# Hybrid S5 block on 8 cores: rotation tables moved from VectorE to GpSimd, four output-map steps moved between the power tables

## The chip, the cores and the metric

The kernel runs as one program on all 8 cores of a Trainium2 chip. Each core computes 256 of the 2048 positions and no core talks to another. The metric is the device time of the slowest core in microseconds (us). One core has five engines with their own instruction streams: TensorE (PE, matmuls; its weight loads are listed as PEld), VectorE (DVE), ScalarE (ACT), GpSimd (POOL) and SyncE (SP), which here only issues DMAs. The streams are ordered against each other by semaphores alone.

## The reference

One layer of a hybrid block, for x of 1 x 2048 x 1024 and a conditioning vector c:

```
mod = silu(c) @ w_ada + b_ada            -> shift, scale, gate, twice
h = RMSNorm(x) * (1 + sc1) + sh1;  z = h @ w_in = [u | p]
u: S5 diagonal complex SSM (32 groups of 16 channels, 64 states)
   state_t = Lambda_bar * state_(t-1) + B_bar u_t
   y = Re(C state_t) + D u_t;  gelu;  @ w_glu;  val * sigmoid(gate)
p: mean of a trailing window (2/4/8/16) minus the token, @ w_pool, scaled
x = x + gt1 * ([y_ssm | y_pool] @ w_out)
gated MLP with causal depthwise conv (width 3), gate gt2, residual; RMSNorm
```

## The kernel before

All matmuls are made of fp32r parts (high and low half), so that each weight tile passes through ScalarE (high part) and VectorE or GpSimd (low part). The program on each core has these stages; times are those of the profile.

**u tiles (about 25 to 181 us).** 16 tiles of 128 chunks' positions are projected by TensorE (`u_tile`). Between their matmuls TensorE also transposes the power tables of the SSM (`flip_powers(r)`, 16 rounds), which VectorE makes two groups at a time in three rotating buffers `t_buf`: `powers_parts(r)` is two products, `powers_sum(r)` their sum. ScalarE copies each transposed round into the table `e` (`e_copy`). The order of VectorE's work in the loop over r is written out by hand in the table `behind`: after round r come entries such as `x_low` (low part of the next x tile, without which TensorE cannot finish the tile), `window_start`/`window_end` (the norm of finished tiles), and `u_out` (a finished tile out of PSUM). VectorE also builds the input map `it` before that loop.

**Scores (181 to 198 us).** TensorE multiplies `e` and `u` into PSUM; VectorE multiplies those by the input map (L1166, L1167) and sums: that is the state at the start of the core's own positions. `st_red` counts it; `flip_mm` counts transposes of u that follow on TensorE.

**State and response (198 to 245 us).** The own 256 positions are 32 chunks of 8. Two things are needed. (1) A scan over chunks: `states` gives each chunk's contribution, `state_columns` transposes it, ScalarE copies it to `z_copy`, `turn` swaps its real and imaginary halves, VectorE multiplies by the rotation tables `s_cos` and `s_sin` (made by doubling in `rotations`, five levels), scans (L1242), and turns back with `back`. (2) The response within a chunk: `response` multiplies the output map `cl` (`out_maps` on VectorE, `channel_map` on GpSimd, 9 steps between them) with the input map, ScalarE copies it to `kern`, `diagonal_in` adds the D term (`kern_done`), and SP spreads `kern` by 32 small DMAs into the Toeplitz matrices `t_mat` (semaphores `ld_tm`, one for each 8 DMAs). `y_within(r)` uses `t_mat`, `y_from_state(r)` uses the scanned states.

**Around it.** `mac_sums` on TensorE form the modulation sums from `mod_raw` tiles, 512 KB each, in five slots: SP's `load_mac(n)` for n of 5 or more waits for `mac_pe` of n-4, so that the eighth and ninth load follow the third and fourth sum. SP's order after the scores is w_pool (waits `flip_mm`), x_own (waits `st_red`), `load_mac` 0 to 8, the 32 DMAs of `t_mat` (wait `tm_zero` and `kern_done`), four `load_unit` (GLU weights), `load_mac` 9 to 12. ScalarE makes the high part of the first GLU weight between its first and second GELU; `part_columns(1)` (gt1) follows the second GELU, and TensorE's last `y_within(7)` waits for it (`part_out`). GpSimd makes the multi-scale window sums (`pool_sum`, semaphore `pooled`) and then the low parts of the GLU weights.

Of the kernel before, what the change touches and what calls it, by code (L numbers as in the profile page):

```python
# [33 lines left out]
CH = 8  # L34
# [89 lines left out]
def build(nc, I):  # L124
# [36 lines left out]
    c_in = [at(f"c_in{i}", 33.125 + 2 * i, [P, G, H]) for i in range(2)]  # L161
    ut = at("ut", 15, [P, G, NC])

    def col(name, i=0, n=1):
# [19 lines left out]
    tb = [at(f"t_buf{i}", o, [P, 2, TROW]) for i, o in enumerate((93.25, 95.3125, 135.25))]  # L184
# [71 lines left out]
    ang_ready, sin_ready, pow_ready, w_ready, tab_ready, it_ready, cl_ready = (sem(n) for n in (  # L256
        "ang_ready", "sin_ready", "pow_ready", "w_ready", "tab_ready", "it_ready", "cl_ready"))
# [17 lines left out]
        "up_g", "up_v", "conv_r", "silu_r", "hid_f", "hid_hi", "hid_lo", "down_mm", "fin_r", "f_sq", "f_mm", "out_r"))  # L275
    fin_g, cl_rest, diag_r, spread_mm = sem("fin_g"), sem("cl_rest"), sem("diag_r"), sem("spread_mm")
# [29 lines left out]
    DIAG_LEVEL = 3  # L306
# [19 lines left out]
    def _(sp):  # L326
# [64 lines left out]
        for n in range(9, NTILE):  # L391
            load_x(n)

# [32 lines left out]
        sp.wait_ge(cl_ready, CH + 1 - CL_DVE)  # L426
# [17 lines left out]
    def _(act):  # L444
# [95 lines left out]
        def part_rows(i):  # L540

            act.wait_ge(*((mac_pe, KD * i) if i else (ada_sh, KD)))
            if i == 1:
                act.wait_ge(cl_ready, CH + 1 - CL_DVE)
# [82 lines left out]
        e_copy(15)  # L627

# [96 lines left out]
    def _(pool):  # L725
# [26 lines left out]
        def scaled_sum(out, gs, a0, a1_, by0, by1):  # L752

            L(TT(out, a0[:, gs], by0.unsqueeze(2).to_broadcast([P, G // 2, H]), ALU.mult))
            L(TT(map_tmp[:], a1_[:, gs], by1.unsqueeze(2).to_broadcast([P, G // 2, H]), ALU.mult))
            return TT(out, out, map_tmp[:], ALU.add)

        def channel_map(out, n, piped, a, x, y, ready):

            parts, order = {}, []  # L760

            def spare(t):

                return out[:, :, n - 1 - (piped - 1 - t) % 2, :]

            def products(t):
                TT(out[:, :, t, :], a[0][:], x(t).unsqueeze(2).to_broadcast([P, G, H]), ALU.mult)  # L767
                if t >= 2:
                    pool.wait_ge(ready, t - 1)
                parts[t] = mark(TT(spare(t), a[1][:], y(t).unsqueeze(2).to_broadcast([P, G, H]), ALU.mult))  # L770

            def step(t):
                order.append(t)
                if t == 0:
                    products(0)
                if t + 1 < piped:
                    products(t + 1)
                if t < piped:
                    need(parts[t])
                    TT(out[:, :, t, :], out[:, :, t, :], spare(t), ALU.add).then_inc(ready, 1)  # L780
                else:
                    pool.wait_ge(ready, len(order) - 1)
                    for i in range(2):
                        gs = slice(i * G // 2, (i + 1) * G // 2)
                        last = scaled_sum(out[:, gs, t, :], gs, *a, x(t)[:, gs], y(t)[:, gs])
                        if i == 0:
                            L(last)
                    last.then_inc(ready, 1)

            return step  # L790


        out_step = channel_map(cl, CH + 1, CH - CL_DVE, c_in, lambda t: x9[:, t], lambda t: y9[:, t], cl_ready)
# [1039 lines left out]
```

## Time and profile before

| | |
|---|---|
| time, median of 3 runs | 542.54 us (541.99 to 542.83) |
| the profiled execution | 541.91 us |
| its span, slowest core (core 1) | 540.3 us |
| spans of cores 0 to 7 | 532.0, 540.3, 530.0, 538.1, 529.1, 539.0, 537.1, 528.0 |
| PE, DVE, ACT, POOL busy | 472.7 (87%), 347.2 (64%), 218.8 (40%), 84.3 (16%) |
| DVE busy 147.8 to 178.65 us | 26.45 of 30.85 us |
| POOL busy before 180 us | nearly nothing after the start |

The span runs from the first to the last instruction of the core, and the time is 1.6 us more than it. Times in the text are us from the start of core 1's span. Busy shares are averages over stages with different limits, so a stage is read from its waits, not from them.

### The profile page before, as it was taken

How to read it: one execution, taken by the hardware profiler on the slowest of the kernel's cores; microseconds unless marked ns; L12 is line 12 of the kernel's file. 1: busy time of each engine (PE TensorE's matmuls, PEld its weight loads, DVE VectorE, ACT ScalarE, POOL GpSimd, SP SyncE). 2: the span in 40 equal slices, each digit the busy share in tenths (PEclk: the TensorE clock that was granted, in tenths of full speed). 3: DMA queues.
4: the chain of work that ended last, by engine and by line, in shares of the span. 5: the costliest groups of instructions: out<-in, count | busy, mean ns of one | idle time of the engine just before them, and what ended most of it. 6: DMA issues, size and time to landing. Idle time of an engine off the chain costs nothing.

```text
span 540.3 us, 10309 instructions; the slowest of 8 cores (528.0 to 540.3 us)
## 1 busy us (share of the span) xinstructions
PE 472.7 (87%) x3510; PEld 400.7 (74%) x3510; DVE 347.2 (64%) x731; ACT 218.8 (40%) x363; POOL 84.3 (16%) x85
## 2 busy tenths in 40 slices
PE   3699989569999897497969985799999999999994
PEld 0266747349777883276739775799999999999993
DVE  4877366589689799960300128777878766776753
ACT  1452554731565132113622443453443444444443
POOL 2000000000000698403663670000000000000000
PEclk9879999979999998868888996899999999999995
DMA  8996531221210819537786841187777666665502
GB/s 211 307 333 204 175 118 40 54 86 58 75 44 7 191 47 281 158 60 204 265 235 235 292 136 39 47 273 235 232 266 240 196 195 192 193 179 176 158 2 78
DMA packets 28579, 87.97 MB, mean 163 GB/s; under 512 B 6832, under 2 KB 7984, under 8 KB 28016
## 3 DMA queue, kind: packets, MB, share of 16 engines
q1 hardware_dynamic: 27952, 86.79, 53.0%
q8 instruction: 29, 0.48, 0.3%
q10 hardware_dynamic: 576, 0.52, 0.3%
q14 instruction: 22, 0.18, 0.1%
HBM read 82.98 MB, written 1.05 MB: 155 GB/s over the span
## 4 chain that ended last, share of the span: by engine, by line
PE 67%; DVE 13%; issue 5%; DMA 5%; SPq 4%; ACT 4%; DVEq 1%; ACTq 0%
PE bank L1737 12%; PE bank L1332 10%; PE bank L1334 10%; PE bank L1333 10%; PE bank L1438 4%; SPq L419 4%; PE bank L1439 4%; PE bank L1445 3%; PE bank L1536 3%; PE bank L1342 2%; DMA mod_raw<-w_adr 2%; PE bank L1385 2%; DMA x_raw<-xu 1%; DMA w_raw<-units 1%; PE bank L1413 1%
## 5 line engine op out<-in xcount | busy, mean ns | idle before, releaser
L505 ACT CAST w_h<-w_raw 128x1024 fp32r<-128x1024 f32 x82 | 84.8, 1048 | 67.9 <-PE bank L1334 50.0
L1332 PE MATMUL bank<-h_h,w_h 128*128 128x258 f32 (+1 forms) x352 | 100.3, 285 | 8.6 <-DVE h_l L1276 8.6
L1334 PE MATMUL bank<-h_h,w_l 128*128 128x258 f32 (+1 forms) x352 | 99.7, 283 | 0.0
L1333 PE MATMUL bank<-h_l,w_h 128*128 128x258 f32 (+1 forms) x352 | 99.7, 283 | 0.0
L1020 DVE TENSOR_TENSOR w_l<-w_raw,w_h 128x1024 fp32r<-128x1024 f32 x66 | 79.8, 1222 | 21.0 <-ACT w_h L505 20.9
L1332 PEld LDWEIGHTS bank<-h_h,w_h 128*128 128x128 f32 x352 | 67.4, 191 | 9.4 <-issue 9.4
L1333 PEld LDWEIGHTS bank<-h_l,w_h 128*128 128x128 f32 x352 | 67.5, 192 | 0.0
L1334 PEld LDWEIGHTS bank<-h_h,w_l 128*128 128x128 f32 x352 | 67.2, 191 | 0.0
L1438 PE MATMUL bank<-wu_h,x_h 128*128 128x512 f32 x120 | 52.4, 437 | 10.2 <-ACT x_h L449 10.2
L1737 PE MATMUL bank<-hid_h,w_h 128*128 128x256 f32 x176 | 50.5, 287 | 2.4 <-DVE w_l L1020 2.4
L1737 PE MATMUL bank<-hid_h,w_l 128*128 128x256 f32 x176 | 50.5, 287 | 0.0
L1737 PE MATMUL bank<-hid_l,w_h 128*128 128x256 f32 x176 | 50.4, 287 | 0.0
L1439 PE MATMUL bank<-wu_l,x_h 128*128 128x512 f32 x120 | 47.9, 400 | 0.0
L750 POOL TENSOR_TENSOR w_l<-w_raw,w_h 128x1024 fp32r<-128x1024 f32 x16 | 37.8, 2374 | 42.1 <-ACT w_h L505 42.1
L1438 PEld LDWEIGHTS bank<-wu_h,x_h 128*128 128x128 f32 x120 | 23.0, 191 | 20.2 <-issue 16.9
L1737 PEld LDWEIGHTS bank<-hid_h,w_h 128*128 128x128 f32 x176 | 34.5, 196 | 2.6 <-issue 2.6
L1737 PEld LDWEIGHTS bank<-hid_l,w_h 128*128 128x128 f32 x176 | 34.4, 196 | 0.0
L1737 PEld LDWEIGHTS bank<-hid_h,w_l 128*128 128x128 f32 x176 | 34.4, 195 | 0.0
L1445 PE MATMUL bank<-wu_h,x_l 128*128 128x512 f32 x120 | 31.8, 400 | 1.4 <-DVE x_l L929 1.4
L767 POOL TENSOR_TENSOR cl<-c_in,x 128x512 f32<-128x512 f32 x4 | 4.2, 1055 | 175.3 <-PE bank L1497 175.3
L1445 PEld LDWEIGHTS bank<-wu_h,x_l 128*128 128x128 f32 x120 | 21.9, 188 | 6.8 <-issue 2.5
L1439 PEld LDWEIGHTS bank<-wu_l,x_h 128*128 128x128 f32 x120 | 23.1, 192 | 3.2
(317 smaller groups left out, 920.3 us busy)
## 6 DMA issues: line engine op xcount, KB each, us to landing
w_raw<-units SPq DMA_DIRECT2D x82, 512.0 KB, 4.8
mod_raw<-w_adr SPq DMA_DIRECT2D x24, 512.0 KB, 10.2
ada<-w_adr SPq DMA_DIRECT2D x16, 512.0 KB, 10.9
x_raw<-xu SPq DMA_DIRECT2D x16, 512.0 KB, 6.1
mod_raw<-w_ada SPq DMA_DIRECT2D x8, 512.0 KB, 5.8
x_own<-xo SPq DMA_DIRECT2D x2, 1120.0 KB, 9.3
wu_raw<-wu SPq DMA_DIRECT2D x4, 512.0 KB, 18.4
it_swapped<-it SPq DMA_DIRECT2D x4, 512.0 KB, 7.3
```

Of the source, the lines that this page charges most:

```text
L419: sp.dma_start(tm[s * H:(s + 1) * H, gs, s * H:], kern[rows, :, 0:P - s * H]).then_inc(ld_tm[q], 16)
L505: A.copy(wh[u % NH][:], raw[u % NR][:]).then_inc(ring_hi, 1)
L750: TT(wl[u % NH][:], raw[u % NR][:], wh[u % NH][:].bitcast(F32), ALU.subtract).then_inc(ring_lo_p, 1)
L1020: TT(wl[u % NH][:], raw[u % NR][:], wh[u % NH][:].bitcast(F32), ALU.subtract).then_inc(ring_lo_d, 1)
L1332: T.matmul(out, sh, mh, start=first, stop=False)
L1333: T.matmul(out, sh, ml, start=False, stop=False)
L1334: return T.matmul(out, sl, mh, start=False, stop=last)
L1438: T.matmul(o, xh[n % 2][:, k], wuh[:, k], start=k == 0, stop=False)
L1439: T.matmul(o, xh[n % 2][:, k], wul[:, k], start=False, stop=False)
L1445: last = T.matmul(o, xl[n % 2][:, k], wuh[:, k], start=False, stop=k == KD - 1)
L1536: last = T.matmul(ps[r % 4][:, g % 4 * P:(g % 4 + 1) * P], ee[:, h, g, :], us[:, h, g, :], start=h == 0, stop=h == 1)
L1737: last = T.matmul(o, s[u % NH][:, ks], m[j % 2][:], start=j == 0 and k % 2 == 0 and n == 0, stop=j == NF - 1 and n == 2, skip_group_check= ...
```

## The change

1. **Rotations on GpSimd.** `rotations` (2 copies and 5 levels of 6 operations) leaves VectorE and stands on GpSimd as the first work after the transposes, signalled by `rot_ready`.
2. **Output map.** GpSimd's four piped steps of `cl` go to VectorE, into the powers loop (`early_map`, after rounds 4, 6, 7 and 8), from a copy of C loaded early (`c_in0`, on SP between the loads of x tiles 11 and 12, behind `p_mm`). GpSimd keeps the last step (`cl_last`). The third `t_buf` moves to other memory, and `e_copy(12)` waits for the four steps.
3. **`diagonal`** (4 small operations) moves on VectorE from after the output maps to after powers round 15. `diagonal_in` moves from between rotation levels to after the decay table.
4. **Zeroing `t_mat`** moves from GpSimd to ScalarE (one operation of 4096 columns after `e_copy(15)`).
5. **Window sums** on GpSimd wait for `x_ready` of 2, the end of the scan.
6. **TensorE**: `response` stands ahead of `state_columns` and `turn`, the first four `mac_sums` behind them; `back(0)` ahead of the other four sums, `back(1)` ahead of the first `y_from_state`.

```diff
+            if n == 11:
+                sp.wait_ge(p_mm, 4)
+                for i in range(2):
+                    sp.dma_start(c_in0[i][:], I["ssm"][:, 2 + i]).then_inc(ld_c0, 16)
...
+            if r == 12:
+                act.wait_ge(cl_first, CH - CL_DVE)
...
+        act.wait_ge(u_mm, NTILE)
+        A.activation(tm[:].rearrange("p g n -> p (g n)"), ones[:, 0:1].to_broadcast([P, G * P]), ACT.Copy, scale=0.0).then_inc(tm_zero, 1)
...
+        pool.wait_ge(t_flip, 16)
+        pool.wait_ge(sq_row, NTILE)
+        pool.wait_ge(u_mm, NTILE)
+        Q.tensor_copy(ec[:, :, 0], cs[:, DOUBLE[0]])
+        L(Q.tensor_copy(es[:, :, 0], sn[:, DOUBLE[0]]))
+        for lev in range(len(DOUBLE)):
+            rotations(lev, turn_tmp)
...
-        pool.wait_ge(cl_ready, CH + 1 - CL_DVE)
...
+        pool.wait_ge(x_ready, 2)
         pool.wait_ge(pt_ready, 1)
...
-        behind = {1: [(x_low, 11)], 3: [(x_low, 12)], 5: [(window_start, 8, 12)], 6: [(window_end, 8, 12, 4), (u_out, 8), (x_low, 13)],
...
+        behind = {1: [(x_low, 11)], 3: [(x_low, 12)], 4: [(early_map, 0)], 5: [(window_start, 8, 12)],
+                  6: [(window_end, 8, 12, 4), (u_out, 8), (x_low, 13), (early_map, 1)],
+                  7: [(u_out, 9), (early_map, 2)], 8: [(u_out, 10), (early_map, 3)], 9: [(x_low, 14), (u_out, 11)], 11: [(window_start, 12, 14)],
+                  12: [(window_end, 12, 14, 5), (x_low, 15), (u_out, 12)], 13: [(u_out, 13)], 15: [(diagonal,)]}
...
         out_maps()
-        diagonal()
-        dve.wait_ge(t_ready, 16)
-        V.tensor_copy(ec[:, :, 0], cs[:, DOUBLE[0]])
-        L(V.tensor_copy(es[:, :, 0], sn[:, DOUBLE[0]]))
-        for lev in range(len(DOUBLE)):
-            rotations(lev, turn_tmp)
-            if lev == DIAG_LEVEL:
-                diagonal_in()
+        dve.wait_ge(rot_ready, 2)
         V.memset(decay[:, :, 0:1], 0.0)
         V.tensor_copy(decay[:, :, 1:], rad8[:].unsqueeze(2).to_broadcast([P, G, NST]))
+        diagonal_in()
...
-        state_columns(0)
-        state_columns(1)
-        mac_sums(range(0, 4))
-        turn(0)
-        turn(1)
-        pe.wait_ge(cl_ready, CH - CL_DVE)
+        pe.wait_ge(cl_first, CH - CL_DVE)
         pe.wait_ge(cl_rest, CL_DVE)
         for r in range(8):
             response(r)
+        state_columns(0)
+        state_columns(1)
+        turn(0)
+        turn(1)
+        mac_sums(range(0, 4))
+        pe.wait_ge(kern_ev, 2)
+        back(0)
         mac_sums(range(4, 8))
```

On VectorE, in the powers loop: `t_buf` and `t_tmp` rows are a round of powers, `stat` rows the norm, `x_l` the low part of an x tile, `u<-bank` a `u_out`. Before, from round 5's sum to round 7:

```order
L1014 TENSOR_TENSOR t_buf_119<-t_buf_119,t_tmp_121 128x2x224 [waits chain_v]
L871 TENSOR_SCALAR stat<-sum_row_65 128x4 [waits sq_ev]
L872 RECIPROCAL stat<-stat 128x4 [waits chain_v]
L1006 TENSOR_TENSOR t_buf_118<-tbase,lc 128x2x224 [waits t_flip]
L1009 TENSOR_TENSOR t_tmp_121<-tbase_64,ls 128x448 [waits t_ready]
```

Of the change, rounds 4 and 5; `cl` rows are the new output-map steps (`c_in_81` and `c_in_82` are `c_in0`):

```order
L1008 TENSOR_TENSOR t_buf_120<-t_buf_120,t_tmp_122 128x2x224 [waits chain_v]
L1022 TENSOR_TENSOR cl<-c_in_81,x_76 128x32x16 [waits ld_c0]
L1025 TENSOR_TENSOR cl<-c_in_82,y_77 128x32x16
L1022 TENSOR_TENSOR cl<-c_in_81,x_76 128x32x16
L1025 TENSOR_TENSOR cl<-c_in_82,y_77 128x32x16
L1034 TENSOR_TENSOR cl<-cl 128x32x16 [waits chain_v]
L1000 TENSOR_TENSOR t_buf_119<-tbase,lc 128x2x224 [waits t_flip]
L1003 TENSOR_TENSOR t_tmp_122<-tbase_64,ls 128x448 [waits t_ready]
L1008 TENSOR_TENSOR t_buf_121<-t_buf_121,t_tmp_123 128x2x224 [waits chain_v]
L865 TENSOR_SCALAR stat<-sum_row_65 128x4 [waits sq_ev]
```

Five operations of the output map stand ahead of round 5's powers; three more stand after round 6, three after round 7 and one after round 8, each ahead of the next round's powers.

On TensorE, after `states` (`i_mat`): `cl,it` rows are `response`, `z_rows` rows `state_columns`, `z_copy,swap` `turn`, `mod_raw` rows `mac_sums`. Before:

```order
L1579 MATMUL bank<-i_mat,ut 32x128 x31
L1594 MATMUL bank<-ident,z_rows 128x128 [waits zt_ev]
L1594 MATMUL bank<-ident,z_rows 128x128 x3
L1342 MATMUL bank<-mod_raw_186,c_columns 32x512 [waits ld_mac0]
L1342 MATMUL bank<-mod_raw_186,c_columns 32x512
...
L1342 MATMUL bank<-mod_raw_189,c_columns 32x512
L1599 MATMUL bank<-z_copy,swap 128x512 [waits zs_ready] x2
L1586 MATMUL bank<-cl,it 32x128 [waits cl_ready,cl_rest]
```

And in the change:

```order
L1557 MATMUL bank<-i_mat,ut 32x128 x31
L1564 MATMUL bank<-cl,it 32x128 [waits cl_first,cl_rest]
L1564 MATMUL bank<-cl,it 32x128 x31
L1572 MATMUL bank<-ident,z_rows 128x128 [waits zt_ev]
L1572 MATMUL bank<-ident,z_rows 128x128 x3
L1572 MATMUL bank<-ident,z_rows 128x128 [waits zt_ev]
L1572 MATMUL bank<-ident,z_rows 128x128 x3
L1577 MATMUL bank<-z_copy,swap 128x512 [waits zs_ready] x2
L1320 MATMUL bank<-mod_raw_188,c_columns 32x512 [waits ld_mac0]
```

The first four modulation sums, ahead of the response before, now stand behind it and behind its wait for VectorE's output maps.

## Rows read from the trace of the kernel before

**Rows 1.** SyncE's waits, 96 to 345 us, core 1: total, times, longest.

```profile
SPq L415 <- DVE kern L1195: 6.0, 1, 6.0
```

**Rows 2.** The same view of core 5.

```profile
SPq L415 <- DVE kern L1195: 5.0, 1, 5.0
```

**Rows 3.** Chain that ended last, 195 to 256 us: start, length, what.

```profile
244.07 6.83 DMA w_raw<-units
...
252.76 1.89 PE bank L1565 x8
```

**Rows 4.** SyncE's DMA issues in order: start, length, queue line, tile.

```profile
198.51 0.33 SPq L407 DMA_DIRECT2D w_pool<-w_pool  x1
...
199.36 17.08 SPq L357 DMA_DIRECT2D mod_raw<-w_adr  x9
222.58 21.26 SPq L419 DMA_DIRECT2D t_mat<-kern  x32
```

**Rows 5.** VectorE in order of time, start, length; idle before it in brackets.

```profile
120.77 0.69 DVE L1031 TENSOR_TENSOR it_tmp<-b_in,y 128x512 f32<-128x512 f32 x1
121.37 0.69 DVE L1040 TENSOR_TENSOR it<-it,it_tmp 128x512 f32<-128x512 f32 x1
...
148.46 0.63 DVE L1006 TENSOR_TENSOR t_buf<-tbase,lc 128x448 f32<-128x448 f32 x1 [0.59 <-PE bank L1497]
...
150.87 0.17 DVE L871 TENSOR_SCALAR stat<-sum_row 128x4 f32<-128x4 f32 x1 [0.71 <-ACT sum_row L466]
...
152.44 0.63 DVE L1006 TENSOR_TENSOR t_buf<-tbase,lc 128x448 f32<-128x448 f32 x1 [1.12 <-PE bank L1497]
...
168.86 0.63 DVE L1006 TENSOR_TENSOR t_buf<-tbase,lc 128x448 f32<-128x448 f32 x1 [0.29 <-issue]
...
178.65 0.16 DVE L877 TENSOR_TENSOR stat<-stat 128x2 f32<-128x2 f32 x1 [0.40 <-ACT stat L478]
```

**Rows 6.** VectorE from 209 to 212 us: the diagonal's first row and what follows it.

```profile
209.89 0.25 DVE L1186 TENSOR_TENSOR eye<-ident 128x16 f32<-128x16 f32 x2
...
211.18 0.76 DVE L1201 COPY s_cos<-cs 128x32 f32<-128x32 f32 x1 [0.17 <-DVE d_diag L1189]
```

**Rows 7.** TensorE in order of time.

```profile
181.45 14.53 PE L1536 MATMUL bank<-u,e 128*128 128x128 f32 x128 [1.51 <-DVE u L955]
195.91 2.52 PE L1543 MATMUL bank<-ident,u 64*128 64x64 f32 x32
...
217.89 1.95 PE L1586 MATMUL bank<-cl,it 128*32 128x128 f32 x64
...
259.44 2.91 PE L1649 MATMUL bank<-pt,w_pool 128*128 128x258 f32 x6
```

**Rows 8.** Weight loads of TensorE at 210 to 215 us: modulation tiles 0 and 3.

```profile
210.33 0.17 PEld L1342 LDWEIGHTS bank<-mod_raw,c_columns 128*32 128x32 f32 x4 [2.48 <-issue]
...
214.87 0.22 PEld L1342 LDWEIGHTS bank<-mod_raw,c_columns 128*32 128x32 f32 x4 [1.21 <-issue]
```

**Rows 9.** Groups of VectorE by line, 199.5 to 211.1 us: count, busy, mean ns.

```profile
L1031 DVE TENSOR_TENSOR c_map_tmp<-c_in,y 128x512 f32<-128x512 f32 x4 | 4.2, 1060 | 0.0
L1028 DVE TENSOR_TENSOR cl<-c_in,x 128x512 f32<-128x512 f32 x4 | 3.8, 950 | 0.0
```

**Rows 10.** Groups of GpSimd by line, 180 to 202 us.

```profile
L780 POOL TENSOR_TENSOR cl<-cl 128x512 f32<-128x512 f32 x4 | 5.0, 1268 | 0.0
L767 POOL TENSOR_TENSOR cl<-c_in,x 128x512 f32<-128x512 f32 x4 | 4.2, 1055 | 175.3 <-PE bank L1497 175.3
...
L754 POOL TENSOR_TENSOR cl<-c_in,x 128x256 f32<-128x256 f32 x2 | 1.2, 616 | 0.1
```

**Rows 11.** GpSimd in order: first and last window sum, first GLU low part.

```profile
202.13 0.79 POOL L811 TENSOR_TENSOR pool_sum<-pt 128x279 f32<-128x279 f32 x1 [0.27 <-POOL cl L756]
...
222.33 0.76 POOL L817 TENSOR_TENSOR pt<-pool_sum,pt 128x258 f32<-128x258 f32 x1
252.28 9.33 POOL L750 TENSOR_TENSOR w_l<-w_raw,w_h 128x1024 fp32r<-128x1024 f32 x4 [29.19 <-ACT w_h L505]
```

More of the change, by code:

```diff
@@ L183, in build @@
     ee = at("e", 167.75, [P, HALVES, G, P])
-    tb = [at(f"t_buf{i}", o, [P, 2, TROW]) for i, o in enumerate((93.25, 95.3125, 135.25))]
+    tb = [at(f"t_buf{i}", o, [P, 2, TROW]) for i, o in enumerate((93.25, 95.3125, 199.75))]
     tb_tmp = [at(f"t_tmp{i}", 97.5 + 1.75 * i, [P, 2, NJ, BASE]) for i in range(2)]
@@ L750, in unit_low @@
             TT(wl[u % NH][:], raw[u % NR][:], wh[u % NH][:].bitcast(F32), ALU.subtract).then_inc(ring_lo_p, 1)
[L752 to L790, printed above, removed]
@@ L793, in _, with rotations @@
-        out_step = channel_map(cl, CH + 1, CH - CL_DVE, c_in, lambda t: x9[:, t], lambda t: y9[:, t], cl_ready)
-        pool.wait_ge(ld_c, 32)
-        pool.wait_ge(t_flip, 16)
-        for tau in range(CH - CL_DVE):
-            out_step(tau)
-        pool.wait_ge(u_mm, NTILE)
-        Q.memset(tm[:], 0.0).then_inc(tm_zero, 1)
-        out_step(CH)
-        pool.wait_ge(cl_ready, CH + 1 - CL_DVE)
+        def rotations(lev, tmp):
+            w = 1 << lev
+            src, dst = slice(0, w), slice(w, 2 * w)
+            cw, sw = (t[:, DOUBLE[lev], :].unsqueeze(2).to_broadcast([P, G, w]) for t in (cs, sn))
+            t1, t2 = (t[:, :, 0:w] for t in tmp)
+            TT(ec[:, :, dst], ec[:, :, src], cw, ALU.mult)
+            TT(t1, es[:, :, src], sw, ALU.mult)
+            TT(es[:, :, dst], es[:, :, src], cw, ALU.mult)
+            L(TT(t2, ec[:, :, src], sw, ALU.mult))
+            ends = [TT(ec[:, :, dst], ec[:, :, dst], t1, ALU.subtract), TT(es[:, :, dst], es[:, :, dst], t2, ALU.add)]
+            if lev == len(DOUBLE) - 1:
+                for end in ends:
+                    end.then_inc(rot_ready, 1)
+            else:
+                L(ends[1])
@@ new lines, in _ @@
+        pool.wait_ge(t_flip, 16)
[5 more added lines that the diff above has]
+            rotations(lev, turn_tmp)
+        pool.wait_ge(ld_c, 32)
+        pool.wait_ge(cl_first, CH - CL_DVE)
+        for i in range(2):
+            gs = slice(i * G // 2, (i + 1) * G // 2)
+            out = cl[:, gs, CH, :]
+            L(TT(out, c_in[0][:, gs], x9[:, CH, gs].unsqueeze(2).to_broadcast([P, G // 2, H]), ALU.mult))
+            L(TT(map_tmp[:], c_in[1][:, gs], y9[:, CH, gs].unsqueeze(2).to_broadcast([P, G // 2, H]), ALU.mult))
+            last = TT(out, out, map_tmp[:], ALU.add)
+            if i == 0:
+                L(last)
@@ L805, in _ @@
+        last.then_inc(cl_last, 1)
+        pool.wait_ge(x_ready, 2)
         pool.wait_ge(pt_ready, 1)
@@ L1039, in step @@
                 t = taus[i]
-                TT(out[:, :, t, :], out[:, :, t, :], tmp[i % 2][:], ALU.add).then_inc(ready, 1)
+                TT(out[:, :, t, :], out[:, :, t, :], tmp[i % 2], ALU.add).then_inc(ready, 1)
             return step
@@ L1617, in _ @@
             response(r)
+        state_columns(0)
[5 more added lines that the diff above has]
+        back(0)
         mac_sums(range(4, 8))
-        pe.wait_ge(kern_ev, 2)
         y_within(0)
+        y_within(1)
         part_cols(1)
-        back(0)
-        y_within(1)
-        y_within(2)
-        pe.wait_ge(cl_ready, CH + 1 - CL_DVE)
+        back(1)
+        pe.wait_ge(cl_last, 1)
         pe.wait_ge(x_ready, 1)
         y_from_state(0)
-        y_within(3)
-        back(1)
         y_from_state(1)
-        y_from_state(2)
-        for r in range(3, 8):
+        for r in range(2, 8):
+            if r == 7:
+                pe.wait_ge(part_out, 2)
+            y_within(r)
             if r == 4:
                 pe.wait_ge(x_ready, 2)
-            if r == 7:
-                pe.wait_ge(part_out, 2)
-            if r > 3:
-                y_within(r)
             y_from_state(r)
```

52 lines of the change are left out of this document (21 added, 31 removed).

## The prediction

> **What bounds the kernel now.** I read the chain that ended last first, because the change lies in one stage of it. From 222.6 to 244 us it is on no computing engine: it runs through SyncE, issuing the 32 small DMAs of `t_mat` back to back, then through the landing of the first GLU weight (6.83 us), the second GELU and gt1 behind it, and so to TensorE's last `y_within` at 252.76 [rows 3]. The order of SyncE's issues says when that block can begin: nine modulation loads end at 199.36 + 17.08 = 216.4, the 32 issues start at 222.58 and take 21.26 us [rows 4]. The waits of SyncE say what lies between: 6.0 us for `kern`, which VectorE finishes with `diagonal_in` [rows 1]. On core 5, nearly as slow as core 1, that wait is 5.0 us [rows 2]. So whatever speeds VectorE up here is worth at most 6.0 us on core 1 and 5.0 on core 5. Past that the block waits for the modulation loads, which this change doesn't make faster.
>
> Those loads were paced by data: TensorE loads tile 0 at 210.33 and tile 3 at 214.87 [rows 8], and the ninth load may only be issued when the fourth sum is done. They in turn stand behind w_pool on SyncE, at 198.51, which waited for transposes that TensorE ends at 195.91 + 2.52 = 198.43 [rows 4, 7], and those stand behind the scores, which began when VectorE gave the last `u`, at 181.45 [rows 7]. So the question is what the change does to 181.45, and that is read from VectorE's order of time in the powers loop.
>
> **The early map steps.** Four steps are 12 operations of 128x512 on VectorE. The nearest rows are the same form of work for the input map, starts 0.60 apart [rows 5]: 12 x 0.60 = 7.2 us, put behind rounds 4 to 8. They are free only where VectorE waits. After round 4 it waits 0.59, 0.71 and 1.12 us up to 152.44, in all 2.4, and 0.29 at 168.86 [rows 5]. I let all these be filled: 7.2 - 2.7 = 4.5 us later at the end of round 15. TensorE is pushed too: its transposes of rounds 7, 8 and 9 stood at 159.7, 162.0 and 163.6, and powers 7, 8 and 9 would now be ready at about 161.0, 165.1 and 168.0, so it stands 4.4 us later from tile 14 on. Nothing else late shows: x tile 12 is issued about 134.5 instead of 127, needed at 143.2; `e_copy(12)` comes at about 176 and its new condition is met at 166.
>
> **The diagonal.** It took from 209.89 to 211.18, less 0.1 for the wait before the copy [rows 6]: 1.2 us. In its new place VectorE has no slack, since the last window of the norm and the last two `u_out` stand behind it. So the scores start at 181.45 + 4.5 + 1.2 = 187.15. The bounds of that lateness of 5.7 us: nothing absorbed is 7.2 + 1.2 = 8.4; every idle of these rows filled, the 0.40 at 178.65 too, is 5.3 [rows 5].
>
> **Rotations on GpSimd.** It could start at about 184.4. A 128x512 product costs it 1.06, a sum 1.27, 256 columns 0.62 [rows 10]; by the line through these, 128, 64 and 32 columns are about 0.4, 0.3 and 0.2. Six operations a level: 6.8 + 3.7 + 2.3 + 1.6 + 1.3, with copies and gaps about 17 us, to 201.5. It is needed at about 217, so even double is hidden. The zeroing of `t_mat` is one ScalarE operation of 4096 columns; it falls into the scores, in which ScalarE has nothing to do for some 15 us. The last map step follows at 201.5 to 207 and is needed after 230.
>
> These rotations run while VectorE reads scores from PSUM, as the map steps did before. The Trainium skill ("SBUF — State Buffer", Who interferes with whom) says that a VectorE instruction with two SBUF inputs contends with a GpSimd one that reads SBUF, and one with at most one SBUF input doesn't. By that rule the four remaining map steps, which now lie mostly beside an idle GpSimd, cost 12 times 0.60 instead of what they cost before. The trace agrees: products took 1060 and 950 ns in the mean beside GpSimd [rows 9], against 0.60 apart alone [rows 5].
>
> **The stage after.** TensorE's transposes of u end at 198.43 + 5.7 = 204.1. VectorE's map steps start at about 205.3 and take 7.2 and a little, 212.7, against 209.97 before. The response (1.95 us, [rows 7]) ends at 214.7; state columns and ScalarE's four copies of 0.59 us (two of `z_copy`, then two of `kern`, in its unchanged order) end at about 217.9; `kern` is done at 218.2, 4.4 us earlier than before. But the modulation loads have moved with the scores: w_pool at 204.2, tile 3 landed at 214.87 + 5.7 = 220.6 [rows 8], the fourth sum at 221.7, the ninth load issued by 216.4 + 5.7 = 222.1. TensorE, through with `turn` at about 218.3, is there in time. SyncE can begin its 32 issues at 222.2 instead of 222.58. **The sum**: 6.1 us of stall taken away, 5.7 us of lateness put in: 0.4 us gained. It is the wait for `kern` that goes and the ninth modulation load that takes its place.
>
> **The window sums.** They took 202.13 to 223.09 [rows 11], 21.0 us, beside a busy VectorE. Taking the shortest of each form in the trace (0.65 for ten sums, 0.22, 0.22, 0.81 and 0.73 for four finishes) and 0.14 between operations gives 18. They now wait for the end of the scan. I work that out as 238.7 (`kern` 218.2, first scan half and its `back` to 225.6, second scan 229.2, then `back(1)` behind `t_mat`'s first eighth and the gt1 columns on TensorE, to about 236.9, and 1.8 on VectorE). So they end at 256.7, up to 259.7. TensorE needs them at 259.0, 0.4 before the present 259.44 [rows 7]. The GLU low parts behind them start at 256.7, not 252.28 [rows 11], and take 2.33 each; TensorE needs the first at 262.7. Both hidden, by 2.3 and 3.7 us. If the cover is gone the price is one for one.
>
> The profiled execution took 541.91, its span 540.3; so 541.5 for it, and 542.1 as a median of runs, since 541.91 lies 0.6 below the median of 542.54.
>
> **The rivals.**
>
> *Balanced (my forecast)*: -0.4 us, 542.1. With 5.3 to 6.8 us of lateness it spans -0.8 to +0.7. Against it on core 5: its wait was only 5.0, which by the same sum makes that core 0.6 us slower; it began 1.3 us below core 1.
>
> *Slower: late window sums or maps.* The lateness is the one of nothing absorbed, 8.4: the 32 issues start at 224.8, +2.3 us. This decides from 6.1 us of lateness on. For it: VectorE is busy 26.45 of 30.85 us from 147.8 on, and the three waits I fill partly follow TensorE's own pace. In it the scan ends 2.7 us later as well, the window sums with 21.0 us at 262, 0.7 behind TensorE. Time 544 to 546, likeliest 544.9.
>
> *Faster: TensorE and the loads do better than moved.* If data of tiles 0 to 3 landed as fast after x_own as SyncE's queue allows on the faster cores (where it waited 7 to 10 us for `kern`), the ninth load would go out when TensorE's sums allow, at about 220.5, and the block at 220.6: -2 us, 540.5. If moreover the lateness were only 4, `kern` at 216.5 would allow -4 to -5, 538. Against it: tiles 0 to 3 were 1.5 us apart on both slow cores.
>
> *The 32 issues get slower.* They used to find the DMA queues drained for 6 us; now three or four modulation tiles are still under way. The nearest row is the same 32 issues at 0.63 us apart [rows 4], of which one took 1.5. If the first eight took that, it is +7 at most; I take nothing, because modulation loads under full queues still took 0.4 each.
> The Trainium skill ("DMA: Bandwidth & Descriptors", Queues, rings and completion order) says that each DMA engine takes descriptors of SyncE's row in ring order. By it `t_mat`'s first DMAs would land behind the tiles, some 1 to 2 us late. No row before shows them so close. That delays `back(1)` and the window sums, not the GLU weight, and gives the same 542.1.
>
> **Chances.** Balanced 0.47; slower by lateness or window sums 0.23, slower issues 0.06; faster 0.24. Measurement tells 0.2%, 1.1 us, from no change. The balanced case lies within it nearly whole (0.45 same, 0.01 each side). So faster 0.25, same 0.45, slower 0.30. Range 539.4 to 545.2, which leaves the tails of both sides, 0.1 each; of the balanced case alone 541.4 to 543.3.
>
> **What would show it.** The scores start 5 to 6 us later; VectorE's waits at 148 to 153 gone; PE waits for `t_buf` in rounds 7 to 9; `kern` done about 218 and SyncE waiting for sums (mod_raw), hardly for `kern`; 32 issues starting within 1 us of 222.2; window sums at 239 to 257 and no TensorE wait for them. It is wrong if the scores start under 186 or over 188.5, if the block of 32 takes over 23 us, or if TensorE waits at the pool matmuls.

## The result: 0.84% slower

The changed kernel took 544.63 us (median of 11 runs, 543.69 to 547.87), the kernel before 541.75 us beside it. The ratio is 1.0084, 95% interval 1.0067 to 1.0102: about 4.5 us slower, where 0.4 us faster was forecast. The profiled execution took 547.41 us; its slowest core, core 5, has a span of 545.9 us. In some executions the cores of one die show a lower granted clock and take longer; all ratios here leave those out. The expectations below name their rivals by letter: A (the late window sums), B (TensorE's new order and the ninth load), C (the late start of the scores, one for one), later T and W.

### The profile after

The chain that ended last, of the changed kernel on core 5 (start, length, what), shows nearly the whole story in one column.

```profile
211.20 0.68 DVE c_map_tmp L1025
...
213.23 1.69 PE bank L1564 x50
214.92 2.38 issue
217.30 0.64 PE bank L1564 x14
...
218.62 0.59 ACT z_copy L653
219.35 3.30 PE bank L1577 x4
222.65 1.92 PE bank L1320 x16
225.09 0.60 SPq L358
225.84 0.58 SPq L424
...
230.50 1.32 SPq L424
231.86 6.08 DMA t_mat<-kern
238.08 3.60 PE bank L1543 x16
...
245.93 0.70 DVE z_other L1225
246.72 0.70 DVE states L1226
247.68 0.66 POOL pool_sum L805
```

From VectorE's map steps it runs through the response (L1564), `turn` (L1577) and the first four modulation sums (L1320) to the ninth modulation load (SPq L358), then into `t_mat`'s first eight DMAs, the landing of these (6.08 us), `y_within(0)` (L1543), the second half of the scan, and then the window sums. Before, it went from the 32 issues over the GLU weight to `y_within` [rows 3], and neither the scan nor GpSimd was on it. `kern` isn't on the new chain.

SyncE's issues of the same core, and below them the landing times of `t_mat`'s DMAs (minimum, median, maximum) in an answer on that tile, stand against [rows 4].

```profile
203.63 0.33 SPq L412 DMA_DIRECT2D w_pool<-w_pool  x1
...
204.49 21.20 SPq L358 DMA_DIRECT2D mod_raw<-w_adr  x9
225.84 22.11 SPq L424 DMA_DIRECT2D t_mat<-kern  x32
```

```profile
DMA to landing us min/median/max: 1.8/2.3/9.0
```

VectorE: `kern` was done at 220.9, and no SyncE wait stood behind it any more ([rows 1, 2] had 6.0 and 5.0 us). VectorE's map steps, from 204.40 on, are followed by its next work at 213.05. Then it has nothing to do for 7.20 us, until ScalarE has copied `kern`.

```profile
204.40 0.68 DVE L1022 TENSOR_TENSOR cl<-c_in,x 128x512 f32<-128x512 f32 x1
205.00 1.10 DVE L1025 TENSOR_TENSOR c_map_tmp<-c_in,y 128x512 f32<-128x512 f32 x1
...
213.05 0.65 DVE L1185 COPY scan_decay<-rad 128x1024 f32<-128x1024 f32 x1
...
220.90 0.29 DVE L1179 TENSOR_TENSOR kern<-kern,d_diag 128x128 f32<-128x128 f32 x1 [7.20 <-ACT kern L656]
```

TensorE, against [rows 7]: the pool matmuls now wait for GpSimd. They do so on five of the eight cores, for 1.2 to 3.7 us.

```profile
222.58 1.92 PE L1320 MATMUL bank<-mod_raw,c_columns 128*32 128x512 f32 x16
...
238.08 3.60 PE L1543 MATMUL bank<-t_mat,ut 128*33 128x128 f32 x16 [4.22 <-DMA t_mat<-kern]
...
266.14 3.78 PE L1623 MATMUL bank<-pt,w_pool 128*128 128x258 f32 x8 [3.70 <-POOL pt L811]
```

One core misleads here. The cores of one execution end up to 18 us apart, and which of them is slowest changes from run to run. So I took the start of each landmark in the profiled execution on all eight cores and averaged (us; "kern done" is the start of `diagonal_in`'s last operation, "issue 1" SyncE's first `t_mat` issue, "states" the start of the last operation that writes them, "late" the first pool matmul less issue 1):

```
kernel                              scores  kern    t_mat    states  pool     late   span
                                            done    issue 1          matmul
before                              180.8   221.8   222.2    242.0   257.6    35.5   534.2
changed                             185.9   219.8   224.0    240.6   261.3    37.3   538.2
e1  sums early                      185.0   220.2   224.2    239.5   259.9    35.7   537.0
e2  mod sums first                  185.2   223.9   224.3    237.9   259.5    35.2   535.9
e3  both                            185.9   224.5   225.1    239.2   260.3    35.2   537.6
e4  both, diagonal late             183.8   222.1   222.7    236.7   257.9    35.3   534.7
e5  mod sums behind response        185.9   223.5   223.9    238.6   259.5    35.5   538.3
e6  the same, diagonal late         184.6   221.7   222.2    236.5   257.3    35.2   535.1
e9  the same, maps late             180.1   221.6   222.1    236.9   257.2    35.0   535.0
e15 changed, sums behind kern       185.6   220.1   224.0    241.4   259.4    35.4   536.9
e13 before, sums behind kern        180.3   218.6   218.9    239.0   254.3    35.4   531.9
e10 before, sums behind scan        180.0   218.1   218.5    238.2   257.6    39.2   536.4
e7  before, issues split            180.6   221.6   222.0    242.6   253.7    31.7   528.9
e14 before, sums b. kern, split     180.1   218.0   218.4    240.0   251.1    32.7   528.0
e16 changed order, best             179.9   219.3   223.1    243.1   257.2    34.1   532.5
e12 e9, split                       180.3   221.6   222.1    239.2   255.0    33.0   530.8
e8  e6, split                       184.8   222.5   223.1    240.4   256.8    33.7   534.9
e11 changed, split                  185.5   220.3   224.6    243.1   262.6    38.0   539.7
```

Kernels with the same work up to the scores start them at 180.0 to 180.8, or at 185.0 to 185.9, so a mean over cores differs by up to 0.9 us from one profiled execution to the next. In e11 and e16 ScalarE's first `t_mat` issue comes 4.0 and 3.4 us ahead of SyncE's, at 220.6 and 219.7.

Two rules can be read off. As long as SyncE issues all 32 DMAs and the window sums aren't late, the pool matmuls come 35.0 to 35.7 us behind the first issue, in ten kernels whose scores, scans and orders differ. Where the window sums stand behind the scan and TensorE waits for them on most cores, they come 19.4 to 20.7 us behind the last states (e10, e11, changed). In e2 they stand behind the scan too, but the scan is earlier and on seven cores they aren't last.

### The profile page after: what moved, and what is told of

Its sections match the earlier page's. It is cut to its first block, busy times and chain, and to the rows that moved or that the text cites. A ratio compares the mean times of both kernels' runs of the same rounds, so it can differ in the third digit from the quotient of the medians.

```text
span 545.9 us, 10317 instructions; the slowest of 8 cores (531.1 to 545.9 us)
## 1 busy us (share of the span) xinstructions
PE 471.1 (86%) x3510; PEld 399.4 (73%) x3510; DVE 337.8 (62%) x711; ACT 222.9 (41%) x364; POOL 81.5 (15%) x104
## 4 chain that ended last, share of the span: by engine, by line
PE 66%; DVE 13%; issue 6%; DMA 6%; ACT 4%; POOL 3%; SPq 2%; DVEq 1%; ACTq 0%; POOLq 0%
PE bank L1711 12%; PE bank L1310 10%; PE bank L1312 10%; PE bank L1311 10%; PE bank L1416 4%; PE bank L1417 3%; PE bank L1514 3%; DMA mod_raw<-w_adr 3%; PE bank L1423 2%; PE bank L1320 2%; PE bank L1363 1%; DMA x_raw<-xu 1%; POOL pool_sum L805 1%; DMA t_mat<-kern 1%; SPq L424 1%
## 5 line engine op out<-in xcount | busy, mean ns | idle before, releaser
L1014 DVE TENSOR_TENSOR w_l<-w_raw,w_h 128x1024 fp32r<-128x1024 f32 x66 | 79.6, 1221 | 20.7 <-ACT w_h L510 20.7
L923 DVE TENSOR_TENSOR x_l<-x_raw,x_h 128x1024 fp32r<-128x1024 f32 x16 | 19.6, 1223 | 10.2 <-ACT x_h L454 9.4
## 6 DMA issues: line engine op xcount, KB each, us to landing
wu_raw<-wu SPq DMA_DIRECT2D x4, 512.0 KB, 17.9
```

Of the source, the lines that this page charges most:

```text
L923: TT(xl[n % 2][:], xraw[n % 2][:], xh[n % 2][:].bitcast(F32), ALU.subtract).then_inc(x_lo, 1)
L1014: TT(wl[u % NH][:], raw[u % NR][:], wh[u % NH][:].bitcast(F32), ALU.subtract).then_inc(ring_lo_d, 1)
```

## The experiments

**e1 to e4: each suspect undone in the changed kernel.**

```diff
 e1, e3, e4   -        pool.wait_ge(x_ready, 2)
              +        pool.wait_ge(cl_last, 1)
 e2, e3, e4   +        mac_sums(range(0, 4))      # behind states(r), before the response
              -        mac_sums(range(0, 4))      # behind turn(1)
 e4           diagonal() back behind out_maps()
```

> The changed kernel, with the window sums on GpSimd started as soon as its own last map step is done, and not behind the scan (x_ready at 2). Theory A (the loss is the window sums behind the scan: they ended at 265.9 on the slowest core and TensorE waited 3.70 us for them at 262.4, while the low parts of GLU came at 265.85 in place of 252.28): the wait goes, 3.7 to 4.5 us come back, the time is 540 to 541 us (ratio to before 0.997 to 1.000). Theory B (the loss is made earlier, by TensorE's new order and the later ninth mod load and t_mat): the wait for the pool sums turns into a wait for the next thing that is late, at most 1.5 us come back, 543 us or more (1.002 or more). Theory C (the scores start 4.5 us later and everything behind them keeps that): the time stays at 544 to 545 (1.005 or more).

> The changed kernel, with TensorE's mod sums 0 to 3 ahead of the response again (they stood behind the response and the turns). Theory B: the ninth mod load is issued by 222.5 in place of 225.8, t_mat's 32 transfers start some 3 us earlier, and TensorE's wait of 4.22 us for t_mat falls to about 1; the window sums behind the scan start up to 3 us earlier, and 2 to 3 us come back: 541.5 to 542.5 us (0.999 to 1.001). Theory A: the window sums still start behind the scan and still end after TensorE wants them; only as much comes back as the scan gets earlier, 0 to 2 us. Theory C: nothing comes back, 544 to 545.

> The changed kernel with both of the former edits: window sums ahead of the scan, mod sums 0 to 3 ahead of the response. Theories A and B together: if they are one chain (the late scan makes the window sums late), the two edits don't add up, and this is as fast as the better of the two, 540 to 541 us. If they are two losses, it is faster than either by 1.5 us or more, 538 to 539.5. Theory C: 543 to 545 for all three.

> The former kernel (window sums early, mod sums 0 to 3 first) with the three steps that make the diagonal back behind the output maps, where they were before; the scores then start 1.2 us earlier. Theory C: the scores' start counts one to one, 1.2 us less than the kernel with both edits. Theories A and B: with the early waits gone, the 1.2 us are behind the start of t_mat's transfers or the scan, and at most 0.5 us is seen.

Ratios to before: e1 1.0074 (1.0057 to 1.0092), e2 1.0058 (1.0037 to 1.0080), e3 1.0062 (1.0032 to 1.0091), e4 1.0021 (1.0002 to 1.0039). Theory A fell as stated: with the sums early hardly anything came back in e1. Theory B's figure for e1 held, the one for e2 did not: e2 had the modulation sums early enough, but then the response stood behind them, `kern` was done at 223.9, and the first issue went out at 224.3, as in the changed kernel. Theory C's figures fit e1, e2 and e3, and e4 does not tell it from the others (1.2 us expected, 2.2 measured, with intervals of 1 to 1.6 us on either); it falls only with e9 below. The table gave the next theory, T, of the 35 us.

Against the changed kernel, e2 is a single edit, and it separates two things. SyncE and the landing times of e2, core 5:

```profile
204.42 18.64 SPq L358 DMA_DIRECT2D mod_raw<-w_adr  x9
227.71 21.10 SPq L424 DMA_DIRECT2D t_mat<-kern  x32
```

```profile
DMA to landing us min/median/max: 1.8/2.1/2.8
```

The ninth load goes out 3.8 us earlier (219.3 against 223.1, means), so the order of TensorE is what holds it. And with that load well ahead, 3.2 us is the most that a DMA of `t_mat` takes to land on any core, where 9.0 was the most in the changed kernel; its first eighth has landed 6.4 us after the first issue, and not 9.9 (means). The states then come 2.8 us earlier, and the window sums, though still behind the scan, are waited for on one core alone, for 0.4 us.

**e5, e6 and e9: other orders, and the early steps undone.**

```diff
 e5, e6, e9   e1, and mac_sums(range(0, 4)) between response and state_columns
 e6, e9       diagonal() back behind out_maps()
 e9           early_map(0..3) out of the powers loop, ahead of out_maps()
```

> The changed kernel with window sums early, and with the mod sums 0 to 3 directly behind the response, ahead of state columns and turns. Theory T (the 32 transfers of t_mat are issued one after another by SyncE in about 21 us, and the pool matmuls come 35.3 us after the first of them, as a mean over cores, in every kernel whose window sums are not late; the time follows that first issue): the ninth mod load goes out some 4 us earlier, so that the first issue waits for kern alone, at 220.2 to 220.8 in place of 223.95, the pool matmuls start at 255.5 to 256.5, and the time is 538 to 540 us (ratio to before 0.993 to 0.998). Theory C (the start of the scores counts one to one): scores start at 185 to 186 as before this edit, so the time stays at 544 to 545 (1.005 or more). A rival to both, mod tiles on the queues ahead of t_mat: t_mat's first eighth lands still later behind them, TensorE waits 5 us or more for it and the gain is under 1 us, 543 to 544.5.

> The former kernel with the diagonal back behind the output maps. Theory T: scores and kern come 1.2 to 1.4 us earlier, so does t_mat's first issue if it waits for kern, and the time is 1.2 us less than the former kernel; if it waits for the last mod load, whose start hangs on the scores too, the same. Rival: nothing more than 0.3 us.

> The kernel of e6 (window sums early, mod sums behind the response, diagonal late) with the four early steps of the output map back behind the scores, on VectorE: all eight of its steps stand there, and the rotations alone are on GpSimd. Scores start 3.6 us or more earlier (181), VectorE's maps end 1 to 2 us later than in e6. Theory T: kern is ready 1 to 2.5 us later than in e6, and so is t_mat's first issue, so the time is 1 to 2.5 us more than e6, though the scores are earlier. Theory C: 3.6 us less than e6.

e5 1.0043 (1.0015 to 1.0070), e6 1.0018 (0.9997 to 1.0040), e9 1.0017 (0.9998 to 1.0036). e5 missed its forecast, as the first issue came at 223.9 and not at 220.5; the 35.5 behind it held. Its time fell where the third rival had put it (543 to 544.5), but not for that reason, since TensorE waited at most 1.6 us for `t_mat` on any core and not 5. The reason for the late first issue stands in ScalarE's order, here of e5 on core 5: its copies of `kern` follow those of `z_copy`, which wait for the state columns, and these now stood behind four sums that waited for data.

```profile
219.23 1.07 ACT L653 COPY z_copy<-bank 128x512 f32<-128x512 f32 x2 [9.48 <-PE bank L1572]
220.19 1.10 ACT L656 COPY kern<-bank 128x512 f32<-128x512 f32 x2
```

e6 came out 1.4 us below e5, with the first issue 1.7 us earlier, as theory T said, though the two intervals overlap. So the diagonal costs time in its new place, ahead of the scores. Behind the output maps it would have fallen into the 7.20 us that VectorE now waits for ScalarE. In e4 against e3 and e6 against e5 its old place makes the first issue 2.4 and 1.7 us earlier, part of which may be the spread of 0.9 us.

e9 answers for the early map steps, and for theory C. The scores started 4.5 us earlier than in e6, VectorE's eight late steps took that away again, the first issue came at the same time (222.1 and 222.2), and so did the end. Neither number of the expectation was right: the early steps were worth nothing and cost nothing next to e6, and an earlier start of the scores was worth nothing by itself.

**e7: is the issue chain the bound?** In the kernel before, half of `t_mat`'s DMAs are issued by ScalarE.

```diff
-        for q in range(4):            # SyncE
+        for q in range(2):
 ScalarE, behind its two copies of kern:
+        act.wait_ge(tm_zero, 1)
+        act.wait_ge(kern_done, 1)
+        t_rows(2)                     # 8 DMAs
         part_rows(1)
+        t_rows(3)                     # 8 DMAs
```

> The kernel before, with one edit: the 16 transfers of t_mat's upper half are issued by ScalarE (8 ahead of its copy of the part rows and 8 behind it), 16 stay on SyncE. Theory T: the last issue comes at 233 to 236 in place of 242.84, the y phase is then bound by the scan (its last states at 242) and by TensorE's own work, and the pool matmuls start 3 to 6 us earlier, 536 to 539 us (0.989 to 0.994). Theory C or any theory in which TensorE's own work or the scan bounds the y phase: no gain over 1 us, 540.5 to 542 us.

Ratio 0.9887 (0.9853 to 0.9921), 6.1 us faster. Core 3 of e7, ScalarE's copy between the two batches that it issues (ACTq):

```profile
223.48 5.34 ACTq L654 DMA_DIRECT2D t_mat<-kern  x8
229.03 0.59 ACT L546 COPY part_row<-bank 128x512 f32<-128x512 f32 x1 [8.37 <-issue]
229.05 5.04 ACTq L654 DMA_DIRECT2D t_mat<-kern  x8
```

The same 32 DMAs are out by 234.1 instead of 0.66 us apart in one file for 21 us [rows 4]. Theory T held; the gain is a little over its range.

**e10: the window sums alone, moved behind the scan in the kernel before.**

```diff
+        pool.wait_ge(x_ready, 2)
         pool.wait_ge(pt_ready, 1)
```

> The kernel before, with the window sums on GpSimd put behind the scan (x_ready at 2), and nothing else. In the kernel before the last states come at 242.0 as a mean over cores and the pool matmuls start at 257.6; with 18.2 us of window sums they are ready at 260.2 to 260.7. Theory A' (this part of the change costs what the two ends differ by): pool matmuls 2.5 to 3.5 us later, 543.5 to 545 us (1.004 to 1.007). Rival (the window sums ahead of the scan hold the port that GpSimd and VectorE share, and moving them speeds VectorE's maps by as much): 541 to 542, no change.

Ratio 1.0001 (0.9979 to 1.0023). The time is the rival's, yet both mechanisms are there and cancel. Core 1 of e10, VectorE, SyncE, GpSimd and TensorE:

```profile
206.13 0.25 DVE L1187 TENSOR_TENSOR eye<-ident 128x16 f32<-128x16 f32 x2
...
207.23 0.20 DVE L1202 COPY s_cos<-cs 128x32 f32<-128x32 f32 x1 [0.17 <-DVE d_diag L1190]
...
213.47 0.42 DVE L1153 TENSOR_TENSOR s_sin<-s_sin,turn_tmp 128x256 f32<-128x256 f32 x1
218.70 0.29 DVE L1196 TENSOR_TENSOR kern<-kern,d_diag 128x128 f32<-128x128 f32 x1 [4.82 <-ACT kern L647]
```

```profile
219.08 20.58 SPq L419 DMA_DIRECT2D t_mat<-kern  x32
```

```profile
239.66 0.65 POOL L812 TENSOR_TENSOR pool_sum<-pt 128x279 f32<-128x279 f32 x1 [38.81 <-DVE states L1249]
...
257.12 0.73 POOL L818 TENSOR_TENSOR pt<-pool_sum,pt 128x258 f32<-128x258 f32 x1
```

```profile
258.10 3.78 PE L1650 MATMUL bank<-pt,w_pool 128*128 128x258 f32 x8 [3.31 <-POOL pt L818]
```

With GpSimd idle the diagonal starts at 206.13 instead of 209.89 [rows 6], the operation that took 0.76 at 211.18 takes 0.20, and VectorE then waits 4.82 us for ScalarE. The first issue comes 3.5 us earlier, 3.7 by the means. Of the 3.7, 0.9 is a start of the scores that was earlier in this execution, before the edit can act; 2.8 us is what lies between scores and first issue. The pool matmuls give it back, waiting 3.31 us for GpSimd. The Trainium skill ("SBUF — State Buffer", Who interferes with whom) has the mechanism: a port pair that VectorE and GpSimd share, held by one of them at a time. The trace agrees: the same copy takes 0.20 against 0.76 us.

**e11, e8, e12: split issues in the changed kernel, in e6 and in e9** (the edit of e7).

> The changed kernel whole, with the 16 transfers of t_mat's upper half issued by ScalarE as in the run on the kernel before. Theory T with A': the issue chain ends some 9 us earlier, but the window sums are still behind the scan: the last states come at 239 to 240, the window sums end at 257.5 to 258.5, the pool matmuls start there (261.3 in the changed kernel), and 3 to 4 us come back, 540 to 541.5 us. Without A' the gain would be the 6 us of the kernel before, 538 to 538.5. Rival (ScalarE's copy of the part rows, behind 8 issues, holds TensorE): no gain.

> The kernel of e6 (window sums early, mod sums behind the response, diagonal late, early map steps kept) with t_mat's issues split over SyncE and ScalarE. Theory T: with neither the issue chain nor the window sums in the way, TensorE's y phase is next; the states come at 236.5, 5.5 us earlier than in the kernel before, t_mat's first eighth at 231.5, 2.5 us later than there. TensorE's 22 to 24 us of y phase from 231.5 then end at 253.5 to 255.5: 534.5 to 537 us, about the same as the kernel before with split issues (535.4), not better by more than 1 us. Rival (the earlier scan, and so the change's order, is worth something once the issues are split): 532 to 534.

> The kernel of e9 (as e6, with all eight map steps behind the scores and only the rotations on GpSimd) with t_mat's issues split. It has the scores of the kernel before and the scan 5 us earlier (last states at 236.9), while kern and t_mat's first issue are where they were. Theory T: 534 to 536, within 1 us of e8 and of the kernel before with split issues, since TensorE's y phase starts with t_mat's first eighth at 231.8. Rival (the earlier scan counts): 532 to 534.

e11 1.0114 (1.0059 to 1.0170), e8 0.9951 (0.9923 to 0.9980), e12 0.9928 (0.9897 to 0.9960). e11 is the plainest of all runs: what is worth 6 us to the kernel before is worth nothing to the changed one, where 3 to 4 us were expected. Core 5 of e11, TensorE:

```profile
238.71 3.59 PE L1553 MATMUL bank<-t_mat,ut 128*33 128x128 f32 x16 [4.57 <-DMA t_mat<-kern]
...
265.08 2.49 PE L1633 MATMUL bank<-pt,w_pool 128*128 128x258 f32 x5 [5.86 <-POOL pt L821]
```

The states come even later than unsplit (243.1), as `t_mat`'s first eighth lands late and `back(1)` stands behind it, and the window sums come 19.4 us behind. e8 and e12 came out 0.6 and 0.4% slower than e7 (for e12 the intervals overlap), outside what theory T and its rival expected of either: the first eighth reached TensorE at 234.4 and 233.4 against 229.4 in e7 (means over cores).

**e13 to e16: window sums between `kern` and the scan's end**, in the kernel before (e13), that with split issues (e14), in the changed kernel (e15), and in the changed kernel with maps and diagonal late and issues split (e16).

```diff
-        pool.wait_ge(x_ready, 2)      # only in e15, e16
+        pool.wait_ge(kern_done, 1)
+        pool.wait_ge(cl_last, 1)      # only in e15, e16
         pool.wait_ge(pt_ready, 1)
```

> The kernel before, with GpSimd's window sums started when kern is done (kern_done at 1), and nothing else: after the maps and rotations of VectorE, but some 20 us ahead of the scan's end. Theory W (beside VectorE's maps and rotations the window sums cost VectorE 3.7 us on the path to kern; behind the scan they are late; between the two they cost little): t_mat's first issue at 218.4 to 219, window sums done by 237 to 240, pool matmuls at 253.8 to 255 (35.3 us behind that first issue), 537 to 539 us (0.992 to 0.996). Rival (they now stretch the scan as much as they stretched the maps, and the states then bound the y phase): t_mat's first issue is early, the last states come at 240 or later, gain under 1 us.

> The former kernel (kernel before, window sums behind kern) with t_mat's issues split over SyncE and ScalarE. Theories T and W together: the 3.7 us and the 6 us of the split add up as far as TensorE's own y phase (22 to 24 us from t_mat's first eighth at 225 to 226) lets them: pool matmuls at 249 to 251, 531.5 to 534 us (0.981 to 0.986), the fastest kernel here. Rival (scan and states bound it at 242): 534.5 to 536, as with split issues alone.

> The changed kernel with the window sums behind kern in place of behind the scan, and nothing else. They end by 240. If their lateness were all that holds the changed kernel back, it would come out like e13, under 539 us. Theory T: its t_mat's first issue stays at 223.9 (behind the ninth mod load), the pool matmuls come 35.3 us later at 259.3, 2 us earlier than in the changed kernel, so that 1.5 to 2.5 us come back: 542 to 543.5 us (1.001 to 1.005).

> The changed kernel with the window sums behind kern, the four early map steps and the diagonal back behind the scores, and t_mat's issues split: of the change, the rotations on GpSimd and TensorE's new order are left. Scores at 180.3; the mod sums 0 to 3 still stand behind response and turns, and the ninth mod load holds t_mat's first issue at 219 to 220. Theories T and W: 533 to 536 us, 1 to 2 us behind e14. Rival (rotations on GpSimd and the earlier scan are worth something once the rest is away): at least 1 us faster than e14.

e13 0.9943 (0.9922 to 0.9965), e14 0.9823 (0.9798 to 0.9848), e15 1.0048 (1.0031 to 1.0065), e16 0.9973 (0.9952 to 0.9994). e13 and e14 came as theories T and W said; **e14, at 532.47 us, is 1.8% faster than the kernel before and 2.6% faster than the changed one**. e15 gave 1.9 us back of the change's 4.5. e16 missed, by 4 us, the far end of its expectation: SyncE of e16 and, below it, of e14, both on core 5.

```profile
199.25 24.38 SPq L358 DMA_DIRECT2D mod_raw<-w_adr  x9
223.78 12.63 SPq L420 DMA_DIRECT2D t_mat<-kern  x16
```

```profile
200.46 16.55 SPq L357 DMA_DIRECT2D mod_raw<-w_adr  x9
221.58 10.19 SPq L419 DMA_DIRECT2D t_mat<-kern  x16
```

Started 1.2 us earlier, the nine loads of e16 end 6.6 us later. TensorE took its first four sums at 210.81 to 216.6 in e14, between states and response; in e16, behind `turn`:

```profile
218.33 1.95 PE L1585 MATMUL bank<-z_copy,swap 128*128 128x512 f32 x4 [0.39 <-ACT z_copy L647]
220.21 1.92 PE L1328 MATMUL bank<-mod_raw,c_columns 128*32 128x512 f32 x16
```

So the last four of the nine loads, which need those sums, came just ahead of SyncE's part of `t_mat`. That cost is there with the scores at 179.9, hence it is none of their lateness. e16 differs from e14 by the rotations on GpSimd as well; that the order of TensorE alone moves the ninth load is shown by e2.

## Why the prediction was wrong

- **Early maps and diagonal, scores 5.7 us later**: right in kind, a little large. Means 5.1; on core 5, 186.29 against 181.83. VectorE's idle times after round 4 [rows 5] are gone.
- **Rotations hidden on GpSimd**: right. They ran from 184.3 to 202.2 on core 5 (17.9 us, 17 forecast).
- **`kern` no longer waited for, the ninth modulation load in its place**: right.
- **"The sum: 6.1 us of stall taken away, 5.7 us of lateness put in" is the step that failed**, at the ninth load. I moved the old pace of the loads along with the scores. For the data that was right: in e2, where the sums come first, the fourth is done 34.0 us after the scores start (34.5 forecast). What failed is that TensorE is "there in time". The first four sums now stood behind response, state columns and `turn`, which ended at 220.4 by the means and at 222.6 on core 5, and not at 218.3; the fourth sum was done at 222.3 (224.5 on core 5), not 221.7, though the scores had started earlier than forecast. And as the four sums now came in one go, the loads that they release were issued one behind the other: from the fourth sum to the end of the ninth load's issue it took 1.5 us, and 0.4 before. By means, the way from the scores to the first issue got 3.3 us shorter (41.3 to 38.0), not 6.1, against 5.1 us of lateness: the block of 32 starts 1.8 us later, where 0.4 us earlier was forecast. None of the orders tried saves it by itself: put first (e2, e3) or in the middle (e5), the sums make `kern` late, and the first issue comes at 223.9 to 225.1.
- **"Both hidden" for the window sums failed second.** Their length was right (18.2 us measured, 18 forecast), their start not: 241.6 by the means and 247.7 on core 5, against 238.7. TensorE's wait at the pool matmuls is one of the signs that the prediction itself had named for being wrong. The scan's second half waits for `back(1)`, that for `t_mat`'s first eighth, which came at 234.0 by the means and 238.1 on core 5, and not about 229. The rival of ring order named this late landing and gave it "1 to 2 us" and no price. It was larger: 9.0 us for the slowest DMA where 3.2 was the most before, and 10.0 us from first issue to `y_within(0)` in the means, 6.5 before. The Trainium skill's rule ("DMA: Bandwidth & Descriptors", Queues, rings and completion order), that each DMA engine takes a row's descriptors in ring order, agrees with these numbers and with e2, where the ninth load is well ahead and the most is 3.2. Cost of the late sums: 1.9 us by the means against e15 (37.3 and 35.4), 1.8 against the kernel before (35.5), and 1.9 us by the ratios of the changed kernel and e15. So a first issue 1.8 us later and 1.8 us more behind it make the 3.6 us by which the pool matmuls are late; the rest of the 4.0 us of mean span and of the 4.5 us in the ratio is within the spread of profiles.
- **The map steps behind the scores** were taken at 7.2 us and a little; they took 8.7 on core 5 (204.40 to 213.05), and `kern` was done at 219.8 by the means, not 218.2. Three operations of 1.10 to 1.21 us still ran beside GpSimd's last map step.
- **What I overlooked on the other side**: in the kernel before, a GpSimd that is idle beside VectorE's maps and rotations is worth about 3 us to the first issue (e10, e13). In the changed kernel it is worth hardly anything, as the first issue waits for the ninth load there (224.0, and 224.2 in e1 with the window sums beside the maps again).
- The time, 544.63 us, lay inside the range, and within its slower rival (544 to 546), but half by luck. That rival's late window sums came; its lateness of 8.4 us did not (5.1), and its first issue at 224.8 (224.0) was reached in another way. The forecast itself said faster.

Not settled: what the 2.38 us of "issue" in the response are. They stand on seven cores (0.45 to 2.54 us), each time behind the 50th of the 64 matmuls, and on seven cores of e15 at the same place. No core of e1 has them, and its first issue is no earlier (224.2), so the late first issue is there without them.

## What to carry to other kernels

When a wait goes, ask which event of the same queue comes next and recompute it through the new order of every engine it hangs on; don't shift its old time. A long file of small DMAs on one issuing engine can be a bound like any engine: look for it first, and try it split over two queues (6.1 us in e7; nothing in e11, where something else came last). Work that is "not needed before X" still has two costs to weigh, what it slows while it runs beside others, and how late it may end; the best of the three places tried here was neither the old nor the new one.

## What was not expected of the hardware

- The same 32 SBUF-to-SBUF DMAs cost 20.8 to 21.7 us of issue on one engine in the kernel before; 16 each on SyncE and ScalarE, 10.2 and 5.3 + 5.0 us at the same time (core 3 of e7).
- Where modulation loads are issued right ahead, the issue itself gets slower too: 12.63 us for 16 in e16, 10.19 in e14, and up to 23.5 us for 32 in the changed kernel. That the loads still under way are the reason is not shown.
- The same stretch of TensorE's work, from `y_within(0)` to the last states of the changed kernel, takes 8.64 us on core 5 at a granted clock of 0.50, the 1.2 GHz level, and 4.98 us on core 0 at 1.00, the 2.4 GHz level. TensorE had waited for `t_mat` just before on both, 4.22 and 2.57 us. So 3.7 us of the late start of core 5's window sums are clock. Core 5, then core 0 (the columns are busy time and count of each engine, then granted clock, DMA share, GB/s):

```profile
238.08:246.72 8.64, 8.64 (x33) 6.13 (x34) 0.69 (x1) 0.00 (x0) 0.00 (x0) 0.50 0.37 60
```

```profile
234.25:239.23 4.98, 4.98 (x37) 4.02 (x38) 0.69 (x1) 0.00 (x0) 0.00 (x0) 1.00 0.34 56
```

- Cores of the kernel before that reach the y phase within about 4 us of each other end it 7.5 us apart, and the clock doesn't explain that. From `y_within(0)` to the pool matmuls core 5 takes 31.75 us and core 4 26.84, at nearly the same clock and with the same busy time of TensorE; it is idle for 7.0 us on core 5 (2.41 us for gt1 and 4.18 us for a GELU among them), and for 2.0 us on core 4. Core 5, then core 4:

```profile
229.43:261.18 31.75, 24.72 (x175) 20.71 (x175) 9.73 (x13) 10.41 (x17) 8.45 (x4) 0.82 0.62 165
```

```profile
227.38:254.22 26.84, 24.84 (x174) 20.73 (x175) 9.35 (x13) 9.97 (x16) 6.84 (x3) 0.81 0.60 153
```
